# Two transformer blocks on one core: the first query chunk of the expert search multiplied head by head

### What does this kernel compute?

```python
q = (ht @ w_query).reshape(T, Hh, 2, PEER_HALF).astype(jnp.float32)
scores = jnp.einsum('thpd,hpkd->thpk', q, sub_keys.astype(jnp.float32))
s_top, i_top = lax.top_k(scores, K)
cand = (s_top[:, :, 0, :, None] + s_top[:, :, 1, None, :]).reshape(T, Hh, K * K)
cand_idx = (i_top[:, :, 0, :, None] * PEER_NKEYS + i_top[:, :, 1, None, :]).reshape(T, Hh, K * K)
best, pos = lax.top_k(cand, K)
expert_idx = jnp.take_along_axis(cand_idx, pos, axis=-1)
gates = jax.nn.softmax(best, axis=-1).astype(h.dtype)
...
u = expert_u[idx]
a = jax.nn.gelu(jnp.einsum('tkd,td->tk', u, xb)) * g
return jnp.einsum('tk,tkd->td', a, expert_v[idx])
```

### Which lines change?

The product of query chunk 0 runs head by head: first both blocks for head 0, then both for head 1. ScalarE copies each head's queries by itself, and each head gets one scores product for all 256 rows in place of one product per 128 rows for two heads. On VectorE the first search stands ahead of the low splits of chunk 1's two blocks, and in the second layer ahead of the norm of the memory rows. On ScalarE the high splits of chunk 1's two blocks stand behind the copies of both heads' scores and ahead of the first exponential; in the second layer the root for the memory rows follows that exponential.

```diff
--- before.py
+++ after.py
@@ -322,6 +322,7 @@
         rope_in, decay_in = sem("rope_in"), sem("decay_in")
         gain_in = [sem("gain_in0"), sem("gain_in1")]
         mix_gain_in, half_ready, x_half = sem("mix_gain_in"), sem("half_ready"), sem("x_half")
+        head_ready, head_taken = sem("head_ready"), sem("head_taken")
         final_rows, final_sq, final_ms, final_root = sem("final_rows"), sem("final_sq"), sem("final_ms"), sem("final_root")
         c_ready, ones_ready = sem("c_ready"), sem("ones_ready")
         x_ready, root_ready, h_ready = sem("x_ready"), sem("root_ready"), sem("h_ready")
@@ -777,6 +778,39 @@
                 n = 1 + 2 * l
                 turn_rows(n, p_h)
 
+                def head_product(l, head):
+
+                    name, mat = ("query", l, 0), ("query", l)
+                    if head == 0:
+                        open_sum(name)
+                    for kb in range(2):
+                        for t in range(TT):
+                            pe.wait_ge(*taken_small(("hT", n, t, kb)))
+                        high, low = split(first_block_of[mat + (0,)] + kb)
+                        for nt in (2 * head, 2 * head + 1):
+                            for k in range(BK):
+                                kk = kb * BK + k
+                                n_tile = slice(nt * P, (nt + 1) * P)
+                                for j, (a, b) in enumerate(((high, hT[0]), (high, hT[1]), (low, hT[0]))):
+                                    mm = nc.tensor.matmul(sum_of(name)[:, head, nt % 2 * S:(nt % 2 + 1) * S], a[:, k, n_tile], b[:, kk, :],
+                                                          start=(kk == 0 and nt % 2 == 0 and j == 0), stop=(kk == KD - 1 and j == 2),
+                                                          skip_group_check=True)
+                        if head and kb == 0:
+                            mm.then_inc(w_used, 1)
+                    mm.then_inc(sum_ready if head else head_ready, 1)
+
+                def head_scores(l, head):
+
+                    pe.wait_ge(keys_in, 16 * (l + 1))
+                    pe.wait_ge(head_taken, l + 1) if head == 0 else pe.wait_ge(*taken_sum(("query", l, 0)))
+                    name = ("scores", l, 0, head)
+                    open_small(name)
+                    for q in range(4):
+                        t, part = divmod(q, 2)
+                        mm = nc.tensor.matmul(small_of(name)[:, q * P:(q + 1) * P], p_qT[:, 0, 2 * head + part, t * P:(t + 1) * P],
+                                              p_keysT[:, 2 * head + part, :], start=True, stop=True)
+                    mm.then_inc(small_ready, 1)
+
                 def scores(c):
 
                     pe.wait_ge(keys_in, 16 * (l + 1))
@@ -789,8 +823,10 @@
                                                   p_keysT[:, 4 * c + q, :], start=True, stop=True)
                         mm.then_inc(small_ready, 1)
 
-                columns_product(("query", l, 0), ("query", l), 0, hT, before=parts_of_hT(n))
-                scores(0)
+                head_product(l, 0)
+                head_scores(l, 0)
+                head_product(l, 1)
+                head_scores(l, 1)
                 columns_product(("query", l, 1), ("query", l), 1, hT)
                 scores(1)
 
@@ -1357,7 +1393,7 @@
                 eqs = [p_eq[:, p, :].rearrange("p (a b) -> p a b", b=TOPK) for p in range(2)]
                 chose_before()
                 if step == 0:
-                    dve.wait_ge(*taken_small(("scores", l, h // 2, t)))
+                    dve.wait_ge(*taken_small(("scores", l, h // 2, t if h > 1 else h)))
                     for p in range(2):
                         chose(V.max(p_top[:, p, 0:8], rows[p]))
                 elif step == 1:
@@ -1420,12 +1456,11 @@
                 n = 1 + 2 * l
                 lows_hT(n)
                 first = query_first[l]
-                lows(first + 2)
+                for step in range(STEPS):
+                    choose(l, 0, step)
+                lows(first + 3)
                 if l == 1:
                     norm(6, m_h, m_h, m_row_gain)
-                lows(first + 3)
-                for step in range(STEPS):
-                    choose(l, 0, step)
                 lows(first + 4)
                 settle()
                 for i in range(UNITS):
@@ -1966,20 +2001,28 @@
                 def take_query(c):
                     take_sum(("query", l, c), columns(p_qT[:, c % 2]))
 
+                def take_head_scores(head):
+                    name = ("scores", l, 0, head)
+                    take_small(name, p_s[:, :, head * S:(head + 1) * S], small_of(name)[:, :].rearrange("p (t k) -> p t k", t=TT))
+
                 def take_scores(c):
                     for t in range(TT):
                         name = ("scores", l, c, t)
                         take_small(name, p_s[:, t, c * 512:(c + 1) * 512], small_of(name)[:, :])
 
                 first = query_first[l]
-                highs(first + 2)
+                act.wait_ge(head_ready, l + 1)
+                did(A.activation(p_qT[:, 0, 0:2, :].rearrange("p a t -> p (a t)"), sum_of(("query", l, 0))[:, 0, :], ACT.Copy), head_taken, l + 1)
+                take_head_scores(0)
+                act.wait_ge(sum_ready, SUM[("query", l, 0)] + 1)
+                did(A.activation(p_qT[:, 0, 2:4, :].rearrange("p a t -> p (a t)"), sum_of(("query", l, 0))[:, 1, :], ACT.Copy),
+                    *taken_sum(("query", l, 0)))
+                take_head_scores(1)
+                highs(first + 3)
+                exponentials(0)
                 if l == 1:
                     norm_root(6, m_h)
-                take_query(0)
-                highs(first + 3)
-                take_scores(0)
                 highs(first + 4)
-                exponentials(0)
                 take_query(1)
                 take_scores(1)
                 highs(first + 5)
```

### What does the profiler show before the change?

How to read it: one execution, slowest core, us unless ns; L and a number is a source line. 1 busy time by engine, 2 the same in 40 slices (tenths; PEclk the granted TensorE clock), 3 DMA queues, 4 the chain that set the end, 5 groups by cost and what they waited for, 6 DMA issues and landing times. The chain is left out here.

```text
span 2386.2 us, 23881 instructions
## 1 busy us (share of the span) xinstructions
PE 2008.0 (84%) x8016; PEld 1248.9 (52%) x8016; DVE 1578.9 (66%) x2973; ACT 1012.5 (42%) x2119; POOL 652.3 (27%) x642
## 2 busy tenths in 40 slices
PE   3998879877877788899877988888878888989998
PEld 2976665322222233379655544434333336868997
DVE  6875766766667676578665766676677655555654
ACT  2342344444444444345333443544454444344543
POOL 0011023443434434110002434443444440400000
PEclk9999999999999999999998999999999999889999
DMA  6785669999999999787455989999999995323553
GB/s 277 285 302 195 218 264 421 421 421 422 421 421 420 422 421 418 295 304 266 148 201 195 421 369 422 411 421 417 421 418 417 421 421 196 124 99 122 184 187 141
DMA packets 112633, 761.92 MB, mean 319 GB/s; under 512 B 12880, under 2 KB 13664, under 8 KB 26368
## 3 DMA queue, kind: packets, MB, share of 16 engines
q0 software_dynamic: 88240, 591.62, 60.8%
q1 hardware_dynamic: 23312, 165.78, 18.8%
q10 hardware_dynamic: 960, 3.01, 0.4%
HBM read 759.32 MB, written 1.05 MB: 319 GB/s over the span
## 5 line engine op out<-in xcount | busy, mean ns | idle before, releaser
L837 PE MATMUL pair<-uv,p_diag 128*128 128x512 f32 x1536 | 755.0, 627 | 188.3 <-ACT p_diag L2005 187.8
L1416 DVE CUSTOM_DVE_ANT_0 uv<-uv,p_h 128x1024 f32<-128x1024 f32 x384 | 470.3, 1225 | 351.2 <-DMA uv<-in_peer_uv,p_idx 350.9
L494 POOL DMA_INDIRECT uv<-in_peer_uv,p_idx x384 | 430.5, 1121 | 721.1 <-PE pair L837 592.2
L837 PEld LDWEIGHTS pair<-uv,p_diag 128*128 128x128 f32 x1536 | 278.1, 195 | 640.1 <-ACT p_diag L2005 377.7
L1084 DVE TENSOR_TENSOR ring_low<-ring,ring_high 128x2048 fp32r<-128x2048 f32 x148 | 336.5, 2288 | 146.5 <-ACT ring_high L1820 144.0
L1820 ACT ACTIVATE ring_high<-ring 128x2048 fp32r<-128x2048 f32 x148 | 278.8, 1908 | 217.0 <-DMA ring<-in_ret_w_in 52.6
L1999 ACT ACTIVATE p_act<-p_dot 128x1 f32<-128x1 f32 x512 | 103.1, 201 | 612.3 <-DVE p_dot L1416 611.0
L642 PE MATMUL pair<-hT_high,ring_high 128*128 128x256 f32 x1056 | 303.9, 288 | 4.7 <-DVE hT_low L1094 3.4
L642 PE MATMUL pair<-hT_low,ring_high 128*128 128x256 f32 x1056 | 298.7, 283 | 0.0
L642 PE MATMUL pair<-hT_high,ring_low 128*128 128x256 f32 x1056 | 298.7, 283 | 0.0
L837 PE MATMUL pair<-uv_high,p_diag 128*128 128x512 f32 x512 | 250.3, 620 | 48.8 <-ACT p_diag L2005 45.0
(11 more groups left out here) (345 smaller groups left out, 2393.1 us busy)
## 6 DMA issues: line engine op xcount, KB each, us to landing
ada<-in_ada_w POOLq DMA_DIRECT2D x50, 512.0 KB, 5.3
ring<-in_ret_w_in SPq DMA_DIRECT2D x24, 1024.0 KB, 6.7
ring<-in_sgu_w_in SPq DMA_DIRECT2D x24, 1024.0 KB, 6.2
ring<-in_peer_w_query SPq DMA_DIRECT2D x16, 1024.0 KB, 4.8
ring<-in_w_up SPq DMA_DIRECT2D x16, 1024.0 KB, 4.9
ring<-in_w_down SPq DMA_DIRECT2D x16, 1024.0 KB, 4.8
mod<-in_ada_w POOLq DMA_DIRECT2D x30, 512.0 KB, 6.4
ring<-in_sgu_w_out SPq DMA_DIRECT2D x12, 1024.0 KB, 4.8
```

The costliest lines, as they stand in the source:

```text
L494: nc.gpsimd.indirect_dma_start(uv_rows[SLOT[l][s]].rearrange("p a d -> p (a d)"), None, experts, bass.IndirectOffsetOnAxis(ap=p_idx[:, k:k ...
L837: mm = nc.tensor.matmul(acc[:, half, :], p_diag[:, n % DIAGS, :], v[:, half * 512:(half + 1) * 512], start=(k == 0), stop=(k == PICKS - 1))
L1416: V.tensor_tensor_reduce(out=u, in0=u, in1=p_h[:, s // PICKS, :], scale=1.0, scalar=0.0, op0=ALU.mult, op1=ALU.add, accum_out=p_dot[:, n % ...
```

### What were the times without the change?

| | |
|---|---|
| median of 3 runs | 2386.43 us (2381.01 to 2391.15) |
| profiled execution | 2387.99 us, span 2386.2 us |
| TensorE matmul busy | 2008.0 us (84%) |
| VectorE busy | 1578.9 us (66%) |
| ScalarE busy | 1012.5 us (42%) |
| GpSimd busy | 652.3 us (27%) |
| gather queue | 591.62 MB, 60.8% of 16 engines |
| HBM read | 759.32 MB |

### What happened to the run time?

The edit cost 0.63% of the run time.

The changed kernel takes 2401.67 us (median of 4 runs, 2398.08 to 2402.48), the kernel before in the same comparison 2385.59 us: a ratio of 1.0063, 95% interval 1.0039 to 1.0088. It is slower by about 16 us. The profiled execution took 2398.08 us, with a span of 2396.3 us.

What follows compares the result with a forecast made beforehand. Both expert phases were taken as bound by transfers. Per layer, 3.4 to 5.5 us gained against 2.5 us of moved loads and 4 to 5 us of idle queues: about 2 us worse, 4 in all, so 2390 us, range 2379 to 2399.

Steps and rivals of the forecast that it cites:

- the idle time of the transfer queues: Among the first gathers of each layer: late eighth and tenth gathers leave the queues dry for 4 to 5 us.
- the first gather leaves only a little sooner: End of the first search: gather issues 3.4 us earlier instead of 8.8; in the second layer about 5.5 us earlier.
- its own two terms: Start of the first search: half of the product, about 5.8 us less, and the low split of 2.3 us gone.
- one more weight block moves among the gathers: Among the first seven gathers of each layer: one more weight block loads there, costing 2.5 us.
- the forecast's own sum: Per layer: 3.4 to 5.5 us gained, 2.5 us of moved loads and 4 to 5 us of idle queues lost.
- the 4 us that it added to the time before: Whole kernel: about 2 us worse per layer, 4 us in all.
- the forecast had the eighth gather at 347 us: First layer: the eighth gather, which needs its buffer, issues near 347 us instead of 341.19, the first expert product near 346.
- The second chunk's product was put at 13 us: First layer: the product starts near 325 us, after some 10 us without matmuls, and ends near 338 us.
- the exponential might not be late and the seven gather buffers might cover the pause of TensorE: Both layers: early start of 8.8 and 10 us kept, 2367 us; faster by over 0.5% had chance 0.09.
- the product head by head: First chunk's product: its extra copies and waits cost the time; a theory of the experiments, no chance given.
- the moved weight blocks: Among the first gathers: weight blocks that now load there cost the time; a theory of the experiments, no chance given.

### Why the prediction missed

The mechanism was the right one and its size was not. The forecast was 2390 us, 4 us above the time before, with a range of 2379 to 2399 us and a chance of 0.77 on a change within 0.5%; the kernel takes 2401.67 us (ratio 1.0063, 1.0039 to 1.0088). The step that failed is the idle time of the transfer queues, put at 4 to 5 us per layer: it measured 9.0 us in the first layer and 8.3 us in the second.

The main cause: the low splits of the second chunk's weights (the subtractions on VectorE that give the low parts of the weights for the second 512 query columns) wait for the whole first search, the one that finds the first gathers' rows, so the second chunk's product ends at 39.9 us after the first query product began and not at 26.2. ScalarE can then make the diagonal matrix for the first expert product only behind the copies of that product's results, so the first expert product comes 10 us later (48.3 against 38.1 us), no buffer comes free for the eighth gather until 51.9 us (41.8 before), and the queues run empty in a phase that moves 421 GB/s. Three runs show it. With the low splits moved into the 5.2 us in which the search waits anyway, the changed kernel takes 2390.98 us, a ratio of 1.0011 (0.9999 to 1.0022). With nothing but one low split moved behind the search, the kernel before takes 2401.32 us, 1.0055 (1.0033 to 1.0076). With 20 filling matmuls ahead of the product, which hold it back by a further 3.9 and 5.2 us in the two layers and leave the first gather where it is, the changed kernel takes 2410.43 us, 1.0095 (1.0075 to 1.0115).

Point by point:

- That the first gather leaves only a little sooner, since the exponential stands behind two high splits: right. 3.4 and 5.5 us sooner were forecast for the two layers, 3.1 and 4.7 us were measured, with a wait of 5.20 us for the exponential. The search itself begins 8.4 us sooner in the first layer (8.5 against 16.9 us after the first query product began); the forecast had 8.8, and its own two terms add up to 8.1.
- That one more weight block moves among the gathers, for 2.5 us: right. Ahead of the first gather the first layer moves 26.88 us x 118 GB/s = 3.2 MB before and 23.83 us x 89 GB/s = 2.1 MB after, one block of 1.05 MB less. Of the 3.1 us won there, 0.6 us are left.
- That the queues run dry for 4 to 5 us in each layer, since the second chunk's product and with it the eighth gather come late: the term that was mis-sized. The first layer loses 9.0 us more than before behind its first gather (4.59 + 6.11 us against 1.70), the second 8.3 us by the same sum. With these the forecast's own sum (gain at the first gather, less the moved block, less the idle queues) gives 3.1 - 2.5 - 9.0 = -8.4 us and 4.7 - 2.5 - 8.3 = -6.1 us, 14.5 us in all; from the first layer's query product to the end the profiled run is 14.5 us longer than before (9.6 and 4.9 us). That the totals agree to the tenth is chance, as each layer is off by 1.2 us, one up and one down. The forecast's terms as they stood give 4.1 to 6.1 us for both layers; the 4 us that it added to the time before is the low end.
- Where the missing microseconds were: the forecast had the eighth gather at 347 us with the product of the first chunk beginning at 299.42, so 47.6 us behind it, and it left at 51.9. From the first expert product to the gather that uses its buffer it took 3.6 us where about 1 us was assumed; the trace before had shown 3.7 us (337.48 to 341.19 us). The second chunk's product was put at 13 us, with a lowered clock in mind, and took 14.0 us from its first to its last matmul (11.5 before), with the granted clock at 0.50, half the full clock or 1.2 GHz, until 326 us. And from 318.9 to 322.4 us, right after the first gather's issue, nothing moved, while before a weight block filled that gap (176 GB/s in the first 2 us); the forecast had no term for it.
- That the exponential might not be late and the seven gather buffers might cover the pause of TensorE, as the way to a faster kernel: they did not. With the exponential ahead of the high splits the first gather leaves 6.6 us sooner than before, and the kernel takes 2396.48 us, 1.0038 (1.0024 to 1.0053).

The rivals: the product head by head isn't the main cause. The run with the low splits in the search's pause keeps it and is back near the time before; the run with one low split behind the search doesn't have it and loses nearly as much as the whole change. Nor are the moved weight blocks: the run with the low splits in the pause has 25.57 us x 83 GB/s = 2.1 MB ahead of its first gather, as little as the changed kernel. A rival that the forecast did not have: when VectorE runs the low splits beside the first gather's issue, that instruction takes 2.82 us and nothing moves for 3.5 us, and with the low splits in the pause it takes 1.03 us and nothing moves for 1.7 us. So up to 1.8 us per layer of what that run wins back may come from there; the run with the product held back by 20 filling matmuls keeps the slow issue and still loses more, so the late product stands as the main cause. The halved clock is a part of the loss in the first layer: with the pause filled by 10 matmuls, the product ended 2.5 us sooner there and the tenth gather left 2.7 us sooner. Whether that shows in the whole time stays open (1.0038, 1.0019 to 1.0057). So does what makes up the last 0.1% (at most 0.2%) with the low splits in the pause: the product head by head, or a second chunk whose product still ends 7.3 us later than before in the first layer.

The Trainium skill, "DMA: Bandwidth & Descriptors", section "Anatomy of one DMA — SWDGE (gpsimd) path", gives a transfer that GpSimd issues a fixed cost of about 2 us besides its bytes, most of it in the completion behind the last byte. The 3.5 us of empty queues behind the first gather's issue in this trace lie ahead of the first byte and so are another cost; the one behind the last byte is not parted from the rest by any run here.

### What carries over to other kernels?

In a phase bound by transfers, look for the first point where a buffer must come free, not for the first transfer: an earlier start is worth only what the buffers can hold until the first consumer runs (here seven gathers of 2.5 us). When work is pulled ahead on one engine, follow what it pushes back to the other end of the same loop, and count loads that used to run ahead of the phase. If an engine stands still for another's result, that pause is the place for the work that was pushed back: here it took the ratio from 1.0063 to 1.0011.

### What did the runs show of the hardware that was not expected?

- A matmul of 128 x 512 with plain float32 operands (identity by ones) takes 0.87 us at the full clock, in two records of 0.43 us: 20 took 17.33 us, 10 took 8.75 us.
- The clock can fall after TensorE has taken up work again. In the second layer of the run with 10 filling matmuls TensorE worked for 8.75 us, paused for 1.87 us and then worked without a gap from 1296.69 us on; the granted clock was 1.00 (2.4 GHz) from 1297 to 1298 us, 0.50 (1.2 GHz) from 1299 to 1301 us and 1.00 again from 1302 us on, 0.72 as the mean of the 6 us from 1297 us on. In the first layer of the same run, with the same pause, it stayed at 1.00.
- A gather's issue takes longer beside a low split on VectorE. With the low splits in the pause the first gather's instruction took 1.03 us and the three behind it 0.94 to 0.97 us, and the fifth 2.36 us, issued at 329.81 us beside a low split that ran from 329.07 to 331.36 us. In the changed kernel the first one is beside a low split and takes 2.82 us. That the one slows the other is read from these coincidences in time.
